# A delta rule's values convolved in the token layout, shifted through HBM, instead of channel by channel after a turn on TensorE

**Profiler page.** The page is one execution under the profiler, slowest core; times in us unless marked ns, Lnnn a source line. Parts: engine busy times, 40 slices in busy tenths (PEclk is TensorE's granted clock), DMA queues, the critical chain, the costliest instruction groups (busy, mean ns, idle before and its releaser), DMA issues.

```text
span 2356.4 us, 28332 instructions
## 1 busy us (share of the span) xinstructions
PE 2344.4 (99%) x11368; PEld 1928.0 (82%) x11368; DVE 1431.4 (61%) x1708; ACT 1179.5 (50%) x1688; POOL 259.5 (11%) x344
## 2 busy tenths in 40 slices
PE   9999999999999999999999999999999999999998
PEld 7888888888888888888888777788888888888887
DVE  6656665675666555665865556476455555457775
ACT  6544454454445444555645455465444444445664
POOL 0063005306300530000000010000000000000000
PEclk9999999999999999999999999999999999999999
DMA  7565457546545754666674454466655655555554
GB/s 223 188 187 169 145 179 191 167 145 185 169 145 179 190 169 162 230 205 202 209 240 161 158 166 145 142 206 221 192 185 188 191 193 181 195 195 190 190 193 142
DMA packets 241425, 430.80 MB, mean 183 GB/s; under 512 B 32276, under 2 KB 36637, under 8 KB 241294
## 3 DMA queue, kind: packets, MB, share of 16 engines
q1 hardware_dynamic: 228240, 413.45, 54.9%
q10 hardware_dynamic: 13054, 15.54, 2.1%
HBM read 423.66 MB, written 5.29 MB: 182 GB/s over the span
## 4 chain that ended last, share of the span: by engine, by line
PE 99%; ACT 0%; issue 0%; DVE 0%; ACTq 0%; POOLq 0%; POOL 0%; DVEq 0%
PE gemm L1352 30%; PE gemm L1354 30%; PE gemm L1353 30%; PE side L944 3%; PE side L1042 1%; PE side L1275 1%; PE side L1290 0%; PE side L1314 0%; PE side L1101 0%; PE side L1046 0%; PE side L1244 0%; PE side L1158 0%; PE side L1149 0%; PE side L1087 0%; PE side L1067 0%
## 5 line engine op out<-in xcount | busy, mean ns | idle before, releaser
L1779 DVE TENSOR_TENSOR weight_lo<-weight_raw,weight_hi 128x1024 fp32r<-128x1024 f32 x776 | 964.5, 1247 | 732.7 <-ACT weight_hi L1380 730.7
L1380 ACT ACTIVATE weight_hi<-weight_raw 128x1024 fp32r<-128x1024 f32 x780 | 821.1, 1056 | 849.1 <-PE gemm L1354 818.9
L1352 PE MATMUL gemm<-weight_hi,x_hi 128*128 128x512 f32 x2368 | 937.8, 396 | 0.3 <-DVE weight_lo L1779 0.3
L1354 PE MATMUL gemm<-weight_hi,x_lo 128*128 128x512 f32 x2368 | 922.8, 390 | 0.0
L1353 PE MATMUL gemm<-weight_lo,x_hi 128*128 128x512 f32 x2368 | 922.0, 389 | 0.0
L1352 PEld LDWEIGHTS gemm<-weight_hi,x_hi 128*128 128x128 f32 x2368 | 444.7, 188 | 97.6 <-issue 8.6
L1354 PEld LDWEIGHTS gemm<-weight_hi,x_lo 128*128 128x128 f32 x2368 | 444.4, 188 | 94.1
L1353 PEld LDWEIGHTS gemm<-weight_lo,x_hi 128*128 128x128 f32 x2368 | 445.0, 188 | 88.8 <-issue 0.5
L1352 PE MATMUL gemm<-weight_hi,lhs_hi 128*128 128x512 f32 x736 | 287.1, 390 | 0.0
L1354 PE MATMUL gemm<-weight_hi,lhs_lo 128*128 128x512 f32 x736 | 286.4, 389 | 0.0
L1353 PE MATMUL gemm<-weight_lo,lhs_hi 128*128 128x512 f32 x736 | 286.3, 389 | 0.0
(11 more groups left out here) (200 smaller groups left out, 1018.9 us busy)
## 6 DMA issues: line engine op xcount, KB each, us to landing
weight_raw<-in_w_in_dram SPq DMA_DIRECT2D x206, 1024.0 KB, 5.1
weight_raw<-in_w_out_dram SPq DMA_DIRECT2D x48, 1024.0 KB, 5.1
weight_raw<-in_w_gate_dram SPq DMA_DIRECT2D x44, 1024.0 KB, 5.1
weight_raw<-in_w_up_dram SPq DMA_DIRECT2D x44, 1024.0 KB, 5.2
weight_raw<-in_w_down_dram SPq DMA_DIRECT2D x44, 1024.0 KB, 5.0
arena<-rel_line ACTq DMA_DIRECT2D x8, 384.0 KB, 6.2
weight_raw<-in_w_in_dram SPq DMA_DIRECT2D x4, 512.0 KB, 6.8
arena<-delta_blocks ACTq DMA_DIRECT2D x16, 128.0 KB, 5.2
```

Source lines behind the costliest of these rows:

```text
L1352: e.matmul(pair[i][:, :], xh[:, s], wh, start=first, stop=False)
L1354: m = e.matmul(pair[i][:, :], xl[:, s], wh, start=False, stop=last)
L1380: return e.activation(o, i, ACT.Copy, scale=scale)
L1779: return e.tensor_tensor(o, x, y, op)
```

**Timings so far.**

- median of 3 runs: 2359.39 us (2358.52 to 2359.48)
- profiled execution, its own time: 2358.32 us
- its span: 2356.4 us
- granted TensorE clock, mean: 0.999
- TensorE busy: 2344.4 us, 99%
- VectorE busy: 1431.4 us, 61%
- ScalarE busy: 1179.5 us, 50%
- GpSimd busy: 259.5 us, 11%
- DMA: 430.80 MB, mean 183 GB/s
- chain that ended last: TensorE 99%

**Computes.**

```python
def _causal_conv_silu(x, w):           # x: (batch, tokens, channels), w: (4, channels)
    kw = w.shape[0]
    s = x.shape[1]
    xp = jnp.pad(x, ((0, 0), (kw - 1, 0), (0, 0)))
    y = sum(w[j].astype(jnp.float32) * xp[:, j:j + s] for j in range(kw))
    return jax.nn.silu(y)

# in the delta rule, per chunk:
rhs = jnp.concatenate([vc * bc[..., None], kc * (bc * jnp.exp(gam))[..., None]], axis=-1)
sol = lax.linalg.triangular_solve(lhs, rhs, left_side=True, lower=True, unit_diagonal=True)
```

**Modification.** For the four value projections alone, the two turns and the taps per channel go. The copied projection is written to HBM behind three rows of zeros ("vout"), and read back three times, one, two and three tokens further up ("vshift"). The four taps are loaded as rows broadcast to all partitions ("vrows"). VectorE multiplies the unshifted values by their tap, GpSimd the three shifted ones, and VectorE adds them up ("vtap"). The SiLU stays; `beta` is applied in place to the whole block ("dv"). Queries and keys keep the old way.

```diff
+    def token_conv(g, slot):
+        put(slot - 2, "vrows", g)
+        put(slot, "kept", f"dv{g}")
+        put(slot + 1, "vout", g)
+        put(slot + 2, "vtap", g, 0)
+        put(slot + 3, "vshift", g)
+        for z in range(1, CONV):
+            put(slot + 6 + z, "vtap", g, z)
+        put(slot + 11, "convsilu", f"dv{g}")
...
-        for key in (f"dk{g}", f"dq{g}", f"dv{g}"):
+        for key in (f"dk{g}", f"dq{g}"):
             if key != "dk0":
                 kept_conv(key, END[key])
+        token_conv(g, END[f"dv{g}"])
...
-        put(s + 36, "dv", g, 0), put(s + 36, "dv", g, 1)
+        put(s + 36, "dv", g)
...
+                live(("raw", key), ("kept", key), ("dve:vtap", n, 0), ("dma:vout", n))
+                live(("y", key), ("vtap", n, 0), ("pe:du1", n))
+                for z in range(1, CONV):
+                    live(("shifted", n, z), ("vshift", n), ("dve:vtap", n, z))
+                for z in range(2):
+                    live(("taps", n, z), ("vrows", n), ("dve:vtap", n, 3))
...
-        live(("bv", g), ("dv", g, 0), ("pe:du1", g))
...
+    s_dram = nc.dram_tensor("before_convolution", (4, CONV - 1 + T, NC), F32, kind="Internal").ap()
...
 TensorE
-        def dv(g, i):
-            w.wait_ge(*at("dve:convsilu", f"dv{g}"))
-            p, y = open_bank("dv", g, i), blk("y", f"dv{g}")
-            for h in range(HB):
-                m = turn(p[:, h * P:(h + 1) * P], y[:, h * T + i * P:h * T + (i + 1) * P])
-            m.then_inc(sem("pe:dv"))
...
 ScalarE
+            load(s_dram[:, 0:CONV - 1, :].rearrange("g r n -> r g n"), over(xfer[0:CONV - 1, 0:NC], 1, 4), "dma:zero_rows")
...
+        def vrows(g):
+            c = 2 * DN_W + g * NC
+            for z in range(2):
+                load(claim("taps", g, z).rearrange("p (j n) -> p j n", j=2),
+                     a["dn_conv_w"][0, 2 * z:2 * z + 2, c:c + NC].unsqueeze(0).broadcast_to([P, 2, NC]), "dma:vrows")
+
+        def vout(g):
+            w.wait_ge(*at("act:kept", f"dv{g}"))
+            w.wait_ge(*at("dve:kept", f"dv{g}"))
+            load(s_dram[g, CONV - 1:CONV - 1 + T, :].rearrange("(t p) n -> p t n", p=P),
+                 by_tile(blk("raw", f"dv{g}")), "dma:vout")
+
+        def vshift(g):
+            w.wait_ge(*at("dma:vout", g))
+            w.wait_ge(sem("dma:zero_rows"), 16)
+            for j in range(1, CONV):
+                load(by_tile(claim("shifted", g, j)),
+                     s_dram[g, CONV - 1 - j:CONV - 1 - j + T, :].rearrange("(t p) n -> p t n", p=P), "dma:vshift")
...
 VectorE
+        def vtap(g, z):
+            y = claim("y", f"dv{g}") if z == 0 else blk("y", f"dv{g}")
+            if z == 0:
+                w.wait_ge(*at("dma:vrows", g))
+                w.wait_ge(*at("act:kept", f"dv{g}"))
+                w.wait_ge(*at("dve:kept", f"dv{g}"))
+                tt(by_tile(y), by_tile(blk("raw", f"dv{g}")), over(tap_row(g, 0), 1, NT), ALU.mult).then_inc(sem("dve:vtap"))
+            else:
+                w.wait_ge(*at("dve:vtap", g, z - 1))
+                w.wait_ge(*at("pool:vtap", g, z))
+                tt(y, y, blk("shifted", g, z), ALU.add).then_inc(sem("dve:vtap"))
...
-        def dv(g, i):
-            bv, hb = claim("bv", g), stat(NT * HB, "hb", g)
-            w.wait_ge(*at("pe:dv", g, i))
-            tt(heads(bv, i), by_head(bank("dv", g, i)), over(hb[:, i * HB:(i + 1) * HB], 2, P), ALU.mult
-               ).then_inc(sem("dve:dv"))
+        def dv(g):
+            y, hb = units(blk("y", f"dv{g}")), stat(NT * HB, "hb", g)
+            w.wait_ge(*at("dve:convsilu", f"dv{g}"))
+            w.wait_ge(*at("dve:dss:ck", g))
+            tt(y, y, over(hb, 2, P), ALU.mult).then_inc(sem("dve:dv"))
...
 GpSimd
+        def vtap(g, z):
+            if z == 0:
+                return
+            S = by_tile(blk("shifted", g, z))
+            w.wait_ge(*at("dma:vrows", g))
+            w.wait_ge(*at("dma:vshift", g))
+            tt(S, S, over(tap_row(g, z), 1, NT), ALU.mult).then_inc(sem("pool:vtap"))
```

More of the change, by code:

```diff
@@ L379 @@
     "scalars": ("gate0", "gate1", "gate2", "fsum", "rel0", "rel1"),
-    "conv": ("convturn", "convtap", "convsilu"),
+    "conv": ("convturn", "convtap", "convsilu"), "vconv": ("vrows", "vout", "vshift", "vtap"),
     "delta": ("dnorm", "dss", "drhs", "ddecay", "dmask", "dsc", "dinv", "dT", "dX", "dY", "dv", "du0",
@@ L401 @@
 for _engine, _names in {
-        "pe": "cols0 cols xturn gate1 fsum rel1 convturn dnorm dsc dX dv du0 dbu du1 do dout chan mdec mscore "
+        "pe": "cols0 cols xturn gate1 fsum rel1 convturn dnorm dsc dX du0 dbu du1 do dout chan mdec mscore "
               "mturn mnum mout ggate2 gsum gscore gkend gstate go gout alog aturn apv fturn",
@@ L405 @@
                "ggabs ggexp ggln gkend gsq gout aexp aturn apv fturn",
-        "dve": "cols xturn kept silu gate0 gate2 fsum rel0 rel1 convtap convsilu dsc dT dX dv dbu do "
+        "dve": "cols xturn kept silu gate0 gate2 fsum rel0 rel1 vtap convtap convsilu dsc dT dX dv dbu do "
                "dgate mdec mm mden mgate mgated yb yhalf ya yres x1w gload ggate0 ggate2 ggate3 gscore ggated anorm res2 res4 fact "
                "fturn fweight",
-        "pool": "nscale dss drhs dmask donorm dgate mrhs msq gsq anorm tail"}.items():
+        "pool": "nscale vtap dss drhs dmask donorm dgate mrhs msq gsq anorm tail"}.items():
     for _name in _names.split():
@@ L414, in signals @@
 def signals(engine, name, args, part):
+    if name == "vtap" and engine == "pool":
+        return args[1] > 0
     if name == "apv" and engine == "act":
@@ L449, in block_table @@
             n = number_of(key) if key not in ("gq", "gk") else 0
-            last = {"dk": ("pe:convturn", key, 2), "dq": ("pe:convturn", key, 2), "dv": ("pe:convturn", key, 2),
+            last = {"dk": ("pe:convturn", key, 2), "dq": ("pe:convturn", key, 2),
                     "mv": ("pe:mnum", n), "gv": ("pe:go", n), "av": ("pe:apv", n, 3)}
-            live(("raw", key), ("kept", key), last.get(kind, ("pe:chan", key, 2)))
+            if kind == "dv":
+                live(("raw", key), ("kept", key), ("dve:vtap", n, 0), ("dma:vout", n))
[5 more added lines that the diff above has]
+            else:
+                live(("raw", key), ("kept", key), last.get(kind, ("pe:chan", key, 2)))
+        if kind in ("dk", "dq"):
+            live(("y", key), ("convtap", key, 0), ("pe:dsc", n, 5))
         if kind in ("dk", "dq", "dv"):
-            live(("y", key), ("convtap", key, 0), ("pe:dv", n, 1) if kind == "dv" else ("pe:dsc", n, 5))
             live(("th", key), ("convsilu", key), ("dve:convsilu", key))
@@ L525, in bank_table @@
     same = {"cols0": "dve", "cols": "dve", "fsum": "dve", "rel1": "dve", "dnorm": "act", "dsc": "dve",
-            "dX": "dve", "dv": "dve", "du0": "act", "dbu": "dve", "du1": "act", "do": "dve", "dout": "act",
+            "dX": "dve", "du0": "act", "dbu": "dve", "du1": "act", "do": "dve", "dout": "act",
             "chan": "act", "mdec": "dve", "mturn": "act", "mout": "act", "gscore": "dve",
@@ L669, in at @@
         return sem(signal), ORDINAL[(signal,) + args]
-    DMAS = {"dma:rel0": 32, "dma:rel1": 16, "dma:gload": 96, "dma:const2": 16,
+    DMAS = {"dma:vrows": 32, "dma:vshift": 48, "dma:vout": 16, "dma:rel0": 32, "dma:rel1": 16, "dma:gload": 96, "dma:const2": 16,
             "dma:cout": 16, "dma:cin": 16, "dma:nout": 128, "dma:nin": 64, "dma:unit": 16, "dma:tout": 64, "dma:tin": 64}
@@ L706, in heads, with tap_row @@
         return by_head(part(ap, i))
+    def tap_row(g, j):
+        r = CONV - 1 - j
+        return part(blk("taps", g, r // 2), r % 2)
     def by_tile(ap):
@@ L1089, in dY @@
             m.then_inc(sem("pe:dY"))
-        def dv(g, i):
-            w.wait_ge(*at("dve:convsilu", f"dv{g}"))
-            p, y = open_bank("dv", g, i), blk("y", f"dv{g}")
-            for h in range(HB):
-                m = turn(p[:, h * P:(h + 1) * P], y[:, h * T + i * P:h * T + (i + 1) * P])
-            m.then_inc(sem("pe:dv"))
         def apply_U(g, i, p):
-            U, bv = heads(blk("U", g), i), heads(blk("bv", g), i)
+            U, bv = heads(blk("U", g), i), heads(blk("y", f"dv{g}"), i)
             for h in range(HB):
@@ L1105, in du0 @@
             w.wait_ge(*at("dve:dY", g, P))
-            w.wait_ge(*at("dve:dv", g, 0))
+            w.wait_ge(*at("dve:dv", g))
             apply_U(g, 0, open_bank("du0", g)).then_inc(sem("pe:du0"))
@@ L1360, in tensor_program @@
         steps = dict(cols0=cols0, cols=cols, xturn=xturn, gate1=gate1, fsum=fsum, rel1=rel1, convturn=convturn, dnorm=dnorm,
-                     ddecay=ddecay, dsc=dsc, dX=dX, dY=dY, dv=dv, du0=du0, dbu=dbu, du1=du1,
+                     ddecay=ddecay, dsc=dsc, dX=dX, dY=dY, du0=du0, dbu=dbu, du1=du1,
                      do=do, dout=dout, chan=chan, mdec=mdec, mscore=mscore, mturn=mturn, mnum=mnum, mout=mout,
@@ L1484, in convtap @@
             s.then_inc(sem("act:convtap"))
+        def vrows(g):
```

(23 more changed lines are left out.)

**Forecast.** TensorE was taken to bound the kernel throughout, busy 99% of the span. Removing turns, 4 x 0.79 + 4 x 0.85 = 6.6 us, all on the path, gave a forecast of 2352.9 us, range 2350.3 to 2357.5.

**Outcome.** Slower: a run takes 0.95% more time than it did.

The changed kernel takes 2382.99 us (median of 5 runs, 2378.98 to 2383.5) against 2359.39: a ratio of 1.0095, with a 95% interval of 1.008 to 1.0109. It is 23.6 us slower. The profiled execution, the fastest of the five, took 2378.98 us with a span of 2377.2, 20.8 more than before, at a mean granted clock of 0.995 instead of 0.999.

A forecast was written before the change was run, and what follows sets the result against it.

The forecast's parts named there:

- the two groups of eight turns: TensorE, each of four value projections: turns ahead of the taps (0.79 us) and turns back (0.85 us) go, 6.6 us in all.
- the 0.79 reckoned: TensorE, group of turns ahead of the taps: 88.82 us to the next projection matmul at 89.61, counted four times.
- What is added lies on engines with room: Store, reads and three GpSimd multiplications of about 2.3 us a group fit, with GpSimd busy 11% of the span.
- Weights are split three slots ahead: Weight splits: a lead of three slots, one slot some 2.9 us of TensorE's work, covers a few microseconds of queue stops.
- VectorE gives up about as much time as it gets: VectorE: twelve short tap operations and two evictions go, about the same time returns in five long ones.
- The strongest way to the other side: ScalarE's store wait and traffic delay weights: 12 us lost against 6.6 won, about 2365 us; slower by over 0.2%: 0.09.
- the 2.5 MB reckoned: HBM: extra traffic for each group, supposed in the opposing case to delay the weights.
- the 6.1 reckoned: Reads of the shifted copies: 512 KB inward on ScalarE's queue lands in 6.1 us.

**Why the prediction was wrong.**

The prediction gave 2352.9 us, 0.72 for faster; the kernel took 2383.0, 23.6 us more than before.

The main cause, as the runs show it: GpSimd's three 128x1024 multiplications by tap rows hold VectorE up just ahead of a step in which VectorE has no time to spare (the norms of keys and queries). VectorE also splits off the low part of every block of weights; these parts come late, and TensorE runs dry once in each of the four groups of heads, for 3.5 to 4.2 us. With the multiplications alone left out, the kernel took 2357.8 us.

1. *TensorE bounds the kernel, and the two groups of eight turns are worth 6.6 us on its path.* About right in the best execution, and half of it in the median. With the products left out, and the additions and the SiLU moved behind the norms, the span of the profiled execution fell by 5.4 us with one wait of 1.4 us left; the median of ten fell by 3.2. One of the rows behind the 6.6 was misread, without harm to the sum: the turns at 88.82 us are those ahead of the norms, which the changed kernel keeps (at 89.47); the ones that go stand at 92.43, and the next matmul of the projection at 93.23, 0.80 us later instead of the 0.79 reckoned.

2. *What is added lies on engines with room, since GpSimd is busy 11% of the span.* This is the step that failed, in two ways. First, the two engines were priced one by one. While GpSimd multiplied, VectorE's additions and weight splits, which read two operands from SBUF, took 3.4 us instead of 1.2. With GpSimd multiplying into a block that nothing reads, so that nothing waited for it, the time was still 2378.8 us. With GpSimd only writing zeros for as long, VectorE kept its 1.2 us, and the kernel took 2365.9. This is a rule of the Trainium skill, page SBUF — State Buffer, section Who interferes with whom: a VectorE instruction with two SBUF inputs contends with a GpSimd instruction that reads SBUF, and not with one that only writes. The traces agree on both halves, 3.42 us beside the products and 1.22 beside the writes. The kernel before shows the price already, a weight split of 2.25 us beside two products of 128x1024 by GpSimd (timelines, kernel before):

```profile
136.87 4.86 POOL L2331 TENSOR_TENSOR arena<-arena,stats 128x1024 f32<-128x1024 f32 x2
138.58 2.25 DVE L1779 TENSOR_TENSOR weight_lo<-weight_raw,weight_hi 128x1024 fp32r<-128x1024 f32 x1
```

As an estimate from that section of the Trainium skill's page SBUF — State Buffer and from the mean product of 2.3 us in the kernel before, a VectorE instruction of 1.2 us beside one takes up to 3.5.

Second, the room was read from a share of the whole span, and there is none at the place where the additions stand; that is the next point.

3. *Weights are split three slots ahead, which covers a few microseconds.* This failed with the step before it: the lead was counted from the program, not read at the place. The additions stand at the slots just ahead of the norms of keys and queries, where VectorE spent 6 us without a split (118.4 to 124.5 us) and came out with five splits to do back to back. The lead is used up there already. Without the products, but with the additions in that place, TensorE still waited 0.65 to 0.73 us a group (2357.8 us in all); with the multiplications done by VectorE instead, 2.4 us (2367.1 us in all); with GpSimd's products, 3.5 to 4.2. With the products kept and the additions and the SiLU moved behind the norms, the kernel took 2359.4 us.

4. *VectorE gives up about as much time as it gets.* True of the sum, 61% busy before and after, but not of the place: the taps per channel were done by 106 us in the first group, and the additions stand between 111 and 122. The changed kernel enters the norms 5.5 us later than the kernel before. Counted from the fifth weight split ahead of the norms, which starts 0.7 us earlier than before (105.30 against 105.98), the way there is 6.2 us longer, which fits 2.4 of waiting for the first product, 4.3 of longer instructions and 3.4 of additions, less 3.8 of the idle time that VectorE had there.

5. *The strongest way to the other side: ScalarE waits for the store and the traffic delays the weights, 3 us a group.* It named the right victim, TensorE without weights, and nearly the right size of one wait, but the wrong cause; that the size came near is luck. The weights landed in 5.0 us as before (5.1), ScalarE stood about 1 us for the store in one group, and all of the traffic was there in the run that took 2357.8 us. (It was also more than the 2.5 MB reckoned: 12.6 MB in all, 3.1 a group, with the tap rows.) What the prediction did not count is that GpSimd's product stands between the landing of the reads and the addition: in the first group the last read landed 10.9 us after its issue, not the 6.1 reckoned, and VectorE waited 2.4 us for the first product. This is not what decided: in the second and third group no addition waited for a product, and TensorE stood 4.1 and 3.5 us all the same. No run issued the reads earlier, so what that would win stays open.

6. *The price of a wait.* None was set for what follows it. After each wait of 3.5 to 4.2 us the granted clock stood at half for 3 to 5 us, and 7 to 12 matmuls stood about 0.43 us apart instead of 0.23: 1.5 to 2.5 us a wait, about 8 in all, beside the 16.0 of the four waits.

How the loss divides between the wait for the products and the running beside them is not a plain sum: over the run without the products, waiting for GpSimd while it only wrote zeros cost 8.1 us, running beside the products without waiting for them 21.0, both together 25.2. An instruction that waits for a product isn't held up by it as well.

**What to carry to other kernels.**

Room on an engine is read at the slot where the work is put, by what the engine does just before and after it, not from its share of the span: five weight splits back to back say that there is none. Price GpSimd and VectorE together wherever VectorE reads two operands from SBUF and GpSimd reads SBUF too; work moved from VectorE to GpSimd "for free" can cost VectorE more than doing it (2383.0 us with the multiplications on GpSimd, 2367.1 with them on VectorE). And a wait of TensorE costs more than its length when the granted clock is lower behind it.

**What was not expected of the hardware.**

- A VectorE instruction of 1.2 us with two SBUF operands took 3.2 to 3.4 us beside GpSimd's products, and the products stretched as well, three in 10.15 us instead of 8.09 where VectorE had an instruction ready all the time. The two engines seem to take turns, one instruction each: as an estimate, three products of 2.3 us, the mean of a like product in the kernel before, and three instructions of VectorE of 1.1 us, as they stand apart back to back, make 10.2.
- GpSimd's writes of zeros, 0.96 us each, left VectorE's instructions of the same form at 1.22 us.
- After the waits of 3.5 to 4.2 us the granted clock was at half for 3 to 5 us. After the waits of 2.4 us in the run with the multiplications on VectorE it fell to half in two of the four groups and stayed at the upper level in the other two. After the waits of 0.65 to 0.73 us the matmuls were back at 0.23 us apart with the second one.
